# Light down products moved behind the next chunk's heavy up products in a mixture-of-experts loop

**Profile.** How to read it: one execution, slowest core, us unless ns; L and a number is a source line. 1 busy time by engine, 2 the same in 40 slices (tenths; PEclk the granted TensorE clock), 3 DMA queues, 4 the chain that set the end, 5 groups by cost and what they waited for, 6 DMA issues and landing times.

```text
span 1673.3 us, 25482 instructions
## 1 busy us (share of the span) xinstructions
PE 1655.7 (99%) x10246; PEld 1299.5 (78%) x10246; DVE 1069.5 (64%) x1662; ACT 877.2 (52%) x1349; POOL 20.0 (1%) x51
## 2 busy tenths in 40 slices
PE   9999999999999999998999999999999999999998
PEld 8888999999999988996666666666656666566667
DVE  7697876665678897866554555644646446455456
ACT  6778644433456778635444544544545446354444
POOL 4000000000000000000000000000000000000000
PEclk9999999999999999998999999999999999999999
DMA  8342453643454443446999999999999999999980
GB/s 337 148 164 102 165 220 144 242 170 152 182 189 162 174 149 117 152 158 251 378 424 413 403 420 416 424 423 394 421 414 421 426 393 423 422 415 424 393 362 28
DMA packets 38124, 485.94 MB, mean 290 GB/s; under 512 B 4192, under 2 KB 6512, under 8 KB 8816
## 3 DMA queue, kind: packets, MB, share of 16 engines
q1 hardware_dynamic: 37824, 484.08, 71.4%
q10 hardware_dynamic: 176, 0.15, 0.0%
HBM read 483.15 MB, written 1.07 MB: 289 GB/s over the span
## 4 chain that ended last, share of the span: by engine, by line
PE 96%; DVE 2%; ACT 1%; DMA 0%; issue 0%; POOL 0%; DVEq 0%; POOLq 0%
PE work L1179 17%; PE work L1180 16%; PE work L1181 16%; PE acc L1527 12%; PE acc L1181 6%; PE acc L1179 6%; PE acc L1552 6%; PE acc L1180 6%; PE acc L1260 1%; PE pv_ps L1490 1%; PE misc L1444 1%; PE misc L1446 1%; PE misc L1428 1%; PE acc L1298 1%; PE misc L1437 1%; PE misc L1542 1%
## 5 line engine op out<-in xcount | busy, mean ns | idle before, releaser
L489 DVE TENSOR_TENSOR w_lo<-raw,w_hi 128x1024 fp32r<-128x1024 f32 x236 | 283.9, 1219 | 84.8 <-ACT w_hi L484 83.1
L1179 PE MATMUL work<-x_r,w_hi 128*128 128x256 f32 x1024 | 296.9, 290 | 0.8 <-DVE gate_b L1976 0.7
L1181 PE MATMUL work<-x_r,w_lo 128*128 128x256 f32 x1024 | 289.6, 283 | 0.0
L1180 PE MATMUL work<-x_r,w_hi 128*128 128x256 f32 x1024 | 289.5, 283 | 0.0
L484 ACT ACTIVATE w_hi<-raw 128x1024 fp32r<-128x1024 f32 x236 | 241.8, 1048 | 66.2 <-PE acc L1181 29.1
L2214 DVE TENSOR_TENSOR w_lo<-raw,w_hi 128x1024 fp32r<-128x1024 f32 x208 | 241.2, 1219 | 30.3 <-ACT w_hi L1008 30.3
L1008 ACT ACTIVATE w_hi<-raw 128x1024 fp32r<-128x1024 f32 x208 | 206.8, 1052 | 95.1 <-DMA raw<-in_moe_w 79.1
L1179 PEld LDWEIGHTS work<-x_r,w_hi 128*128 128x128 f32 x1024 | 196.0, 191 | 8.7 <-issue 6.2
L1180 PEld LDWEIGHTS work<-x_r,w_hi 128*128 128x128 f32 x1024 | 196.1, 192 | 1.0 <-issue 0.7
L1181 PEld LDWEIGHTS work<-x_r,w_lo 128*128 128x128 f32 x1024 | 196.1, 191 | 0.0
L1179 PE MATMUL work<-w_hi,bias_r 128*128 128x512 f32 x448 | 178.7, 399 | 2.7 <-DVE w_lo L2214 2.7
(11 more groups left out here) (356 smaller groups left out, 3234.4 us busy)
## 6 DMA issues: line engine op xcount, KB each, us to landing
raw<-in_moe_w SPq DMA_DIRECT2D x102, 2048.0 KB, 13.1
raw<-in_mix_w SPq DMA_DIRECT2D x33, 2048.0 KB, 8.1
spare<-in_moe_w SPq DMA_DIRECT2D x33, 2048.0 KB, 13.2
x<-in_moe_w SPq DMA_DIRECT2D x33, 2048.0 KB, 12.9
raw<-in_dense_w SPq DMA_DIRECT2D x21, 2048.0 KB, 8.2
raw<-in_ple_w SPq DMA_DIRECT2D x4, 2048.0 KB, 9.5
raw<-in_mix_w SPq DMA_DIRECT2D x4, 512.0 KB, 6.7
spare<-in_ple_p SPq DMA_DIRECT2D x2, 1024.0 KB, 10.2
```

The source lines that it names most:

```text
L489: eng.tensor_tensor(unit(w_lo, g), raw_part(g), unit(w_hi, g).bitcast(F32), ALU.subtract).then_inc(split_ok, 1)
L1179: pe.matmul(out, stat[0], move[0], start=start, stop=False, skip_group_check=True)
L1180: pe.matmul(out, stat[0], move[1], start=False, stop=False, skip_group_check=True)
L1181: return pe.matmul(out, stat[1], move[0], start=False, stop=stop, skip_group_check=True)
```

**Timings so far.**

| what | value |
|---|---|
| median of 3 runs | 1673.92 us (1673.84 to 1674.81) |
| profiled execution | 1675.24 us, span 1673.3 us |
| TensorE (PE) busy | 1655.7 us, 99% of the span |
| VectorE (DVE) busy | 1069.5 us, 64% |
| ScalarE (ACT) busy | 877.2 us, 52% |
| bytes moved | 485.94 MB, mean 290 GB/s |
| granted TensorE clock | 0.997 of full speed |

**Task.**

```python
def swiglu(x, w1, w3, w2):
    return (jax.nn.silu(x @ w1) * (x @ w3)) @ w2

def moe_ffn(xn, router_w, router_b, w1, w3, w2):
    ...
    for e in range(N_EXPERTS):
        out = out + gate[..., e:e + 1] * swiglu(xn, w1[e], w3[e], w2[e])
    return out
```

**Modification.** The light down products of chunk c are no longer the last of chunk c; they stand in chunk c+1 between its heavy up and its light up products (those of the very last chunk stand behind the loop). The loads follow the new order of use: heavy 0, heavy 1, light 5 of the chunk before, light 2, light 3, heavy 4. The copy of the light result `y_light`, which needs the last light down product of a couple, moves on ScalarE from behind unit 3 to behind unit 9 of the next couple's first chunk. The order of ScalarE and VectorE is otherwise as it was.

```diff
+        chunk_order = [(0, 0, 0), (0, 0, 1)]
+        for g in range(COUPLES * FC):
+            if g:
+                chunk_order += [(g // FC, g % FC, 0), (g // FC, g % FC, 1), ((g - 1) // FC, (g - 1) % FC, 5)]
+            chunk_order += [(g // FC, g % FC, t) for t in (2, 3, 4)]
+        chunk_order.append((COUPLES - 1, FC - 1, 5))
...
-                n = CHUNKS_J * i + CHUNKS_C * c + t
+                n = chunk_at[(i, c, t)]
                 if n >= SLOTS:
-                    oi, old = divmod(n - SLOTS, CHUNKS_J)
-                    oc, ot = divmod(old, CHUNKS_C)
+                    oi, oc, ot = chunk_order[n - SLOTS]
...
                     if c == 0:
-                        take_y("couple", i)
+                        ge(act, m_used, "couple", i, HEAVY_Q, HEAVY_Q, UNITS_HELD)
+                        act.activation(y_sb, acc[0][:, :], ACT.Copy)
...
                     for q in range(8, 10):
                         hi_m("couple", i, n + q)
+                    if c == 0:
+                        act.wait_ge(l_used, i * LIGHT_N + 1)
+                        act.activation(y_light, quad[3], ACT.Copy).then_inc(m_y, 1)
...
                     up("couple", i, 1, c)
                     if c == 4:
                         turn_gates("couple", i)
+                    if c:
+                        for ft in range(FT):
+                            down_light(i, c - 1, ft)
+                    elif i:
+                        for ft in range(FT):
+                            down_light(i - 1, FC - 1, ft)
                     for k in range(KT):
                         up_light(i, c, k)
                     turn("couple", i, c)
...
                         if ft == 2:
                             turn_light(i, c)
-                    for ft in range(FT):
-                        down_light(i, c, ft)
...
+                for ft in range(FT):
+                    down_light(COUPLES - 1, FC - 1, ft)
```

More of the change, by code:

```diff
@@ L538, in half_slot @@
             return raw[s // 2][:, (s % 2) * HALF:(s % 2 + 1) * HALF]
+        chunk_order = [(0, 0, 0), (0, 0, 1)]
[4 more added lines that the diff above has]
+        chunk_order.append((COUPLES - 1, FC - 1, 5))
+        chunk_at = {key: n for n, key in enumerate(chunk_order)}
         def chunk_slot(i, c, t):
-            s = (CHUNKS_J * i + CHUNKS_C * c + t) % SLOTS
+            s = chunk_at[(i, c, t)] % SLOTS
             if s < RING:
@@ L547, in wait_chunk @@
         def wait_chunk(eng, i, c, t):
-            n, s = divmod(CHUNKS_J * i + CHUNKS_C * c + t, SLOTS)
+            n, s = divmod(chunk_at[(i, c, t)], SLOTS)
             eng.wait_ge(chunk_full[s], 16 * (n + 1))
@@ L657, in _ @@
                     for i in range(COUPLES):
-                        if i:
-                            light = expert_of(slice(2 * i + 1, 2 * i + 2))
                         heavy = expert_of(slice(2 * i, 2 * i + 1))
                         for c in range(FC):
-                            for t in range(CHUNKS_C):
-                                if i or c or t >= SLOTS:
-                                    load_chunk(i, light if t in (2, 3, 5) else heavy, c, t)
+                            if i or c:
+                                load_chunk(i, heavy, c, 0)
+                                load_chunk(i, heavy, c, 1)
+                                if c:
+                                    load_chunk(i, light, c - 1, 5)
+                                else:
+                                    load_chunk(i - 1, light, FC - 1, 5)
+                                    light = expert_of(slice(2 * i + 1, 2 * i + 2))
+                                load_chunk(i, light, c, 2)
+                                load_chunk(i, light, c, 3)
+                                load_chunk(i, heavy, c, 4)
+                    load_chunk(COUPLES - 1, light, FC - 1, 5)
                     sp.wait_ge(extra_ok, 1)
```

**Effect.** The kernel now needs 2.7% more time.

The changed kernel takes 1720.05 us (median; 1717.37 to 1724.13) against 1674.37 us before on the same chip: a ratio of 1.0273, 95% interval 1.0261 to 1.0286, so 46 us slower. The profiled execution took 1724.13 us, its span is 1722.1 us, 48.8 us more than before; it was the slowest of the four.

A forecast was written before the change was run, and what follows sets the result against it. TensorE, busy without a gap, was taken to set each chunk's cost, with loads at their limit beside it. Net 1.04 us on 27 boundaries (28 us) plus 4 us for tokens made 32 us: 1705 us, range 1692 to 1716.

The forecast's parts named there:

- The sum for a chunk boundary: At each of 27 chunk boundaries: 1.44 us of TensorE waiting less 0.4 us saved, net 1.04 us, together 28 us.
- Main cause, foreseen: At the chunk's end: light down products cover unit 0's latency with 3.6 us of work; moved, TensorE waits about 1.44 us.
- The gain that was claimed: Light blocks side by side: one entrance (about 0.10 us) and one exit (0.2 to 0.3 us) go, estimated 0.4 us a chunk.
- waits about 1.44 us: After the last heavy down product, done at about 1047.58, TensorE waits for unit 0, ready at about 1049.02.
- the 1.2 predicted: At three changes of couple the next tokens are split ahead of unit 0: estimated 1.2 us more each, 4 us together.
- The forecast of 32 us: Whole kernel slower by 28 us from 27 chunk boundaries plus 4 us from three changes of couple.
- The strongest other way: Unit 0 split early enough, 0.4 us on 27 boundaries remain, loads keep pace: about 1663 us; faster by over 0.2%: 0.07.
- they get easier: Loads in the expert loop, at DMA share 1.00 and 421 GB/s before, get easier with a longer chunk; no size given.

**Why the prediction was right in its mechanism and too small in its size.**

**The step that failed.** The sum for a chunk boundary, 1.44 us of waiting for the next chunk's first weights less 0.4 us for one change of product kind saved, priced TensorE's wait as idle time alone. It had no term for the clock: behind six of the 27 waits the granted clock was half and each cost about 1.6 us more, 9.6 us together. And its 1.44 us for the wait was too small: the runs showed 1.65 us. With the wait filled by useless products, and so without the half clock, the kernel took 1712.98 us, inside the range of 1692 to 1716; the changed kernel took 1720.05.

**Main cause, foreseen.** The light down products stood where they covered a latency: ScalarE and VectorE finish the light hidden values before they split the next chunk's first weights. Moved away, they leave TensorE waiting for the low part of unit 0, the first part of those weights: 42.3 us in 27 waits, none before. This is shown: with units 0 and 1 (and the next tokens) split ahead of the light hidden values, and the new orders of products and loads kept, the waits vanish and the kernel takes 1665.36 us in place of 1720.05.

**The gain that was claimed, right.** The prediction took 0.4 us a chunk for one change less between split and plain products. With the wait taken away a chunk takes 29.58 us where it took 29.98: 0.40 us. Before, TensorE was busy without a gap and the DMA share was 1.00; the loads still followed the faster pace.

**The wait, sized too low.** The step "waits about 1.44 us" took the wait from the end of the last heavy down product (start plus 0.23 us) to the end of unit 0's split. A usual chunk with the wait takes 31.23 us and one without it, with unit 0 split early, 29.58: 1.65 us are lost. At the boundary that was read for the prediction, the second of a couple, the two products around the wait start 1.88 us apart (1062.38 and 1064.26), less the usual 0.23: 1.65 us as well. VectorE ends unit 0 there at about 1064.05, which gives the predicted 1.44; the 0.21 us from there to the product's start were left out. At most other boundaries this distance is 0.11 us shorter (VectorE does less ahead of unit 0), but the heavy up products of the chunk take 0.10 us more than with unit 0 early (11.07 against 10.97 us), which the sum did not have either. So a usual boundary costs 1.65 - 0.40 = 1.25 us, not 1.04.

**The sixth chunk, left out.** Behind it VectorE builds the next couple's gates ahead of unit 0 (963.74 to 964.76 us in the first couple, partly while ScalarE splits its half): 0.43 us more in each of four couples. At the changes of couple the next tokens cost 1.07 us more, close to the 1.2 predicted.

**The clock, missed altogether.** The sum priced a wait by its length alone. Behind six of the seven longest waits (1.78 us and up to 2.4 us) the granted clock stood at half for about 3.4 us, and eight products lost 0.2 us each. A sixth chunk with it took 33.33 us, the one without it 31.72: 1.61 us. Over a change of couple it was 33.93 us, and 32.35 with the wait filled: 1.58 us. Six together are 9.6. This too is shown: with about as many useless products as the wait is long, the clock stayed at 1.00, sixth chunks took 31.71 us and the kernel 1712.98 us.

A statement of the Trainium skill, "TensorE: Matmul & The Clock Gate", section "HAM oscillation — how this bites in real kernels", bears on this: in a loop where TensorE waits again and again its clock gate falls back to half rate, and the loss is half the throttled time. The trace agrees on the loss: half of the 3.4 us at 1.2 GHz is 1.7 us, against about 1.6 measured. It does not agree on the waits that do it: those of the page are longer than the 1.78 us that sufficed here.

**The whole.** From the first turn to the last (797.40 to 1665.15 us after, 797.14 to 1616.29 before) the chunks took 48.6 us more. Of that 27 x 1.25 = 33.8 us are the plain wait less the gain, 4 x 0.43 = 1.7 the gates, 3 x 1.07 = 3.2 the tokens, and 9.6 the clock, together 48.3. The forecast of 32 us held the first and third only, and the first too small; so 1705 us missed 1720.05, and the range up to 1716 ended short of it. These parts are those of the profiled execution, the slowest. In the median execution the clock's part is smaller, an estimated 7 us: the medians with and without the filled wait are 7.1 us apart.

**The strongest other way.** That unit 0 comes early enough did not happen, but the time named for it, 1663 us, is what the kernel with unit 0 put early nearly reached: 1665.36. The changed order is sound as far as TensorE and the loads go; what it lacks is the same change in the order of the two engines that feed it.

**The loads.** The prediction said that they get easier; their share fell to 0.97 and no product waited for one. They are not free to be moved by themselves: with the new load order under the old product order the kernel took 1693.36 us, and in its fastest execution, of 1687.71 us, TensorE waited 11.4 us for light down blocks.

**What to carry to other kernels.**

Work that stands between two dependent steps of a busy engine may be what hides the latency of its helpers: before moving it, list what the helpers do from the last input they need to the first output that is waited for, in their own order, and move that order along with the work. Size a wait from start to start of the products around it, and look at the granted clock behind it; a wait of about 2 us cost up to 1.6 us more in half-speed products.

**What was not expected of the hardware.**

The half clock came behind single waits as short as 1.78 us on an engine that was otherwise busy without a gap, and not behind the waits of 1.37 to 1.48 us in ordinary chunks. The same wait of 1.78 us had it in three couples and not in the second, and with the new load order under the old product order waits of up to 1.9 us did not have it (clock 1.00 over the whole loop). So the length of the wait alone does not decide; what else does stays open. The executions of the changed kernel spread from 1717.37 us (mean granted clock 0.995) to 1724.13 us (0.991), those with the wait filled from 1712.35 to 1714.69 us. That the spread comes from how many waits end in a half clock fits these numbers but is not shown.

The DMA share of 1.00 at 421 GB/s was no wall: in the kernel with unit 0 early, with 0.40 us less a chunk, it was still 1.00 to 1.01 and the rate 420 to 428 GB/s in 30 us stretches (416 to 422 before), and no product waited.
